# A two-pass hybrid decoder layer on eight cores: lower bounds in new places, keys of two tiles turned together, and another order of TensorE's work in the second pass

**Profiler page.** The page is one execution under the profiler, slowest core; times in us unless marked ns, Lnnn a source line. Parts: engine busy times, 40 slices in busy tenths (PEclk is TensorE's granted clock), DMA queues, the critical chain, the costliest instruction groups (busy, mean ns, idle before and its releaser), DMA issues.

```text
span 747.3 us, 11380 instructions; the slowest of 8 cores (744.1 to 747.3 us)
## 1 busy us (share of the span) xinstructions
PE 729.5 (98%) x4397; PEld 638.0 (85%) x4397; DVE 449.3 (60%) x720; ACT 397.2 (53%) x589; POOL 163.7 (22%) x201
## 2 busy tenths in 40 slices
PE   5999899999999999999999999999999999999998
PEld 4777799999989887888888888888889899988996
DVE  4797746766675584564645545466777666564531
ACT  4666544443433265765757575667544656454330
POOL 1012557525253302223131322132400000000000
PEclk9999999999999999999999999999999999999999
DMA  8976575453544396566608051625236577645511
GB/s 220 279 229 200 133 248 171 127 172 125 146 152 127 110 300 192 149 170 182 184 25 216 28 156 55 157 61 162 103 128 212 184 259 234 226 144 195 177 50 56
DMA packets 57829, 120.32 MB, mean 161 GB/s; under 512 B 4016, under 2 KB 32944, under 8 KB 55856
## 3 DMA queue, kind: packets, MB, share of 16 engines
q1 hardware_dynamic: 57776, 119.59, 53.2%
HBM read 104.83 MB, written 14.75 MB: 160 GB/s over the span
## 4 chain that ended last, share of the span: by engine, by line
PE 86%; DMA 5%; DVE 3%; POOL 2%; ACT 1%; issue 1%; SPq 1%; DVEq 0%; ACTq 0%; POOLq 0%
PE banks L116 19%; PE banks L118 19%; PE banks L117 19%; PE banks L1901 4%; PE banks L1900 4%; PE banks L1898 4%; PE banks L1799 3%; PE banks L1813 2%; DMA r_spare<-in_weights 2%; PE banks L535 2%; PE banks L1787 2%; PE banks L1766 2%; PE banks L1790 2%; DVE w_lo L266 1%; PE banks L1820 1%; DMA p_x_tok<-in_x_tok 1%
## 5 line engine op out<-in xcount | busy, mean ns | idle before, releaser
L116 PE MATMUL banks<-w_hi,x_hi 128*128 128x512 f32 (+1 forms) x632 | 225.4, 357 | 1.5 <-DVE w_lo L266 1.5
L118 PE MATMUL banks<-w_hi,x_lo 128*128 128x512 f32 (+1 forms) x632 | 221.3, 350 | 0.0
L117 PE MATMUL banks<-w_lo,x_hi 128*128 128x512 f32 (+1 forms) x632 | 221.1, 350 | 0.0
L116 PEld LDWEIGHTS banks<-w_hi,x_hi 128*128 128x128 f32 x632 | 119.3, 189 | 17.4 <-issue 1.6
L118 PEld LDWEIGHTS banks<-w_hi,x_lo 128*128 128x128 f32 x632 | 119.0, 188 | 17.1
L117 PEld LDWEIGHTS banks<-w_lo,x_hi 128*128 128x128 f32 x632 | 119.3, 189 | 15.3
L261 DVE TENSOR_TENSOR w_lo<-raw,w_hi 128x1024 fp32r<-128x1024 f32 x48 | 56.5, 1220 | 22.4 <-ACT w_hi L246 22.1
L246 ACT CAST w_hi<-raw 128x1024 fp32r<-128x1024 f32 x48 | 47.9, 1047 | 23.4 <-DMA raw<-in_weights 12.4
L313 ACT CAST x_hi<-x_raw 128x1024 fp32r<-128x1024 f32 (+1 forms) x34 | 33.9, 996 | 41.7 <-PE banks L118 36.0
L318 DVE TENSOR_TENSOR x_lo<-x_raw,x_hi 128x1024 fp32r<-128x1024 f32 (+1 forms) x34 | 46.5, 1368 | 8.0 <-ACT x_hi L313 7.9
L251 ACT ACTIVATE w_hi<-raw,w 128x512 fp32r<-128x512 f32 x56 | 36.8, 716 | 16.0 <-DMA raw<-in_weights 13.3
(11 more groups left out here) (248 smaller groups left out, 1614.1 us busy)
## 6 DMA issues: line engine op xcount, KB each, us to landing
raw<-in_weights SPq DMA_DIRECT2D x100, 512.0 KB, 5.6
x_raw<-in_x_t SPq DMA_DIRECT2D x30, 512.0 KB, 4.9
p_x_tok<-in_x_tok SPq DMA_DIRECT2D x16, 512.0 KB, 5.7
keys<-p_turned SPq DMA_DIRECT2D x16, 512.0 KB, 4.1
a_cb<-gate_sums SPq DMA_DIRECT2D x8, 1024.0 KB, 6.7
kst<-keys SPq DMA_DIRECT2D x14, 512.0 KB, 6.4
values<-p_v_stage SPq DMA_DIRECT2D x16, 256.0 KB, 3.3
a_v_raw<-values SPq DMA_DIRECT2D x4, 1024.0 KB, 10.3
```

The lines of the kernel that those rows point to most:

```text
L116: nc.tensor.matmul(out, l_hi, r_hi, start=first, stop=False)
L117: nc.tensor.matmul(out, l_hi, r_lo, start=False, stop=False)
L118: return nc.tensor.matmul(out, l_lo, r_hi, start=False, stop=last)
```

**Timings so far.**

| what | value |
|---|---|
| median of 3 runs (lowest to highest) | 752.57 us (749.32 to 812.97) |
| profiled execution, its own time | 749.09 us |
| its span on the slowest core (core 1) | 747.3 us |
| spans of the eight cores | 744.1 to 747.3 us |
| granted TensorE clock, mean of each core | 0.999 to 1.000 |
| busy share PE / DVE / ACT / POOL | 98% / 60% / 53% / 22% |
| first matmul of core 1 | 8.9 us after its first instruction |

**Computes.**

```python
h = rms_norm(x, norm1_w)
hq, hf, hi, hg, fq, fk, fv, ff = split(h @ w_in)      # 4 x 512, 3 x 512, 8 columns
# HGRN2, 4 heads: lb = lower bounds (softmax and cumulative sum over layers, less the first)
f = lb + (1 - lb) * sigmoid(hf);  k = 1 - f
S_t = diag(f_t) S_{t-1} + k_t i_t^T;  o_t = S_t^T q_t   # then rms_norm(o) * silu(hg)
# FoX, 8 heads of 64: q, k normed per head, c = cumsum(log_sigmoid(ff + bias))
p = softmax(q k^T + c_t - c_s, causal);  o = p v
x = x + concat(o_a, o_b) @ w_out
x = x + relu(rms_norm(x) @ w_up)^2 @ w_down
```

**Modification.** Nothing is computed differently; calls are put in other places, one subtraction goes to another engine, and two functions are split. `turns_at(n)` says which turns stand behind `job(FK, n)`: none for an even n below 14, those of tiles n-2 and n-1 for an odd one, that of tile n-1 for 14 and 15. ScalarE, VectorE, SP and TensorE follow it.

```diff
+    def turns_at(n):
+
+        if n >= LAST:
+            return (TURNS + n - 1,)
+        return (TURNS + n - 2, TURNS + n - 1) if n % 2 else ()
...
-            turn(TURNS + n - 1)          # so too copy_turn (ACT), low_turn (DVE), store_turn (SP)
+            for r in turns_at(n):
+                turn(r)
...                                       # ACT, end of the first pass
+        log_sigmoid()
         cut_hi(nc, act, c, HF, (0,))
-        log_sigmoid()
...                                       # DVE, first pass; weigh_heads no longer sums
+        def sum_squares(g, n):
+            i = norm_index(g, n)
+            dve.wait_ge(squared, i + 1)
             dve.wait_ge(head_rstd, 3 * i)
             nc.vector.tensor_reduce(qss[:], heads(work[:]), AX.X, ALU.add).then_inc(head_sums, 1)
...
+        cut_lo(nc, dve, c, HF0, (0, 1))
         lower_bounds()
-        lower_bounds_left()
-        cut_lo(nc, dve, c, HF0)
+        cut_lo(nc, dve, c, HF0, (2, 3))
+        weigh_heads(FQ, 0)
+        sum_squares(FQ, 0)
         output_gate(0)
         output_gate(1)
-        weigh_heads(FQ, 0)
         cut_lo(nc, dve, c, FK, (0,))
         norm_heads(FQ, 0)
         weigh_heads(FQ, 1)
+        sum_squares(FQ, 1)
         cut_lo(nc, dve, c, FK, (1,))
+        lower_bounds_left()
         norm_heads(FQ, 1)
         cut_lo(nc, dve, c, FK, (2, 3))
...
         weigh_heads(FK, 0)
+        sum_squares(FK, 0)
         cut_lo(nc, dve, c, FV, (3,))
+        weigh_heads(FK, 1)
         norm_heads(FK, 0)
-        weigh_heads(FK, 1)
+        sum_squares(FK, 1)
...
+        gate_sums()
         cut_lo(nc, dve, c, HF, (0,))
         inputs(0)
-        gate_sums()
...                                       # PE, first pass
         job(FV, 0)
+        job(FV, 1, range(DT // 2))
         turn(TURNS)
-        job(FV, 1, range(DT // 2))
...                                       # POOL, second pass
         for s in range(EARLIER):
+            decayed_key(s - 1)
             if s % 2 == 0:
                 cut_values(s // 2)
-            decayed_key(s - 1)
             low_logs(s)                   # no longer for s == EARLIER - 1
...                                       # ACT: copy_out(h - 1) goes from ahead of forget(s) to behind log_forget(s)
...                                       # DVE, second pass
+        def last_low_logs():
+
+            s = EARLIER - 1
+            dve.wait_ge(lnf_hi_done, s + 1)
+            nc.vector.tensor_tensor(lnf_lo[:, s % 2], lnf[:], lnf_hi[:, s % 2].bitcast(F32), ALU.subtract).then_inc(lnf_lo_done, 1)
...
-                score(h, 2, 3)
-                finish(h - 1)
-                score(h, 4)
+                score(h, 2, 3, 4)         # finish(h - 1) now begins the odd step
...
-                    cut_lo(nc, dve, c, OUT0, (1, 2))
+                    cut_lo(nc, dve, c, OUT0, (1,))
+                    last_low_logs()
...
         low_mix(0)
+        cut_lo(nc, dve, c, OUT0, (2,))
         score(h, 0, 1, 2)
...                                       # PE, second pass
-            if s > 2:
+            if s > 2 and s % 2 == 1:
                 half(HF, s, 0)
             gather(s - 2)
...
             elif s % 2 == 0:
-                values(h - 1, 4, 5)
                 if s == BETWEEN + 1:
                     total_between()
                 scores(h, 0, 1)
+                if s > 2:
+                    half(HF, s, 0)
                 half(HF, s, 1)
+                values(h - 1, 4, 5)
                 scores(h, 2, 3)
-                fold(h - 1)
                 half(HI, s, 0)
                 scores(h, 4, 5)
                 sums(s - 1)
                 half(HI, s, 1)
             else:
+                fold(h - 1)
                 turn(h, 0, 1)
                 half(HF, s, 1)
                 values(h, 0, 1)
                 turn(h, 2, 3)
                 half(HI, s, 0)
                 values(h, 2, 3)
                 sums(s - 1)
-                turn(h, 4, 5)
-                half(HI, s, 1)
+                half(HI, s, 1)            # at s == EARLIER - 1 as before
+                turn(h, 4, 5)
```

More of the change, by code:

```diff
@@ L672, in _ @@
             load_tokens(n + 2)
-            store_turn(TURNS + n - 1)
+            for r in turns_at(n):
+                store_turn(r)
             store_v(n)
@@ L846, in _ @@
                 cut_hi(nc, act, c, HI, (0, 1))
-            copy_turn(TURNS + n - 1)
+            for r in turns_at(n):
+                copy_turn(r)
             if part == 2:
@@ L879, in output_gate @@
             nc.vector.scalar_tensor_tensor(c.g_own[:, n], src, c.rstd[:, n:n + 1], sig[:, n], ALU.mult, ALU.mult).then_inc(c.acc_free, 1)
-            dve.wait_ge(c.acc_free, JOB[(HG, n)] + 1)
+            dve.wait_ge(c.acc_free, JOB[(HG, n)] + 1 + 1)
             by_head = c.g_own[:, n].rearrange("p (h e) -> p h e", h=HH)
@@ L1029, in _ @@
             weigh_heads(FK, n)
+            sum_squares(FK, n)
             if part in (0, 1):
@@ L1037, in _ @@
             norm_heads(FK, n)
-            low_turn(TURNS + n - 1)
+            for r in turns_at(n):
+                low_turn(r)
             if done:
@@ L1116, in _ @@
             job(FK, n)
-            turn(TURNS + n - 1)
+            for r in turns_at(n):
+                turn(r)
             if part == 2:
@@ L1308, in low_logs @@
         def low_logs(s):
-            if s < EARLIER:
+            if s < EARLIER - 1:
                 pool.wait_ge(lnf_hi_done, s + 1)
@@ L1428, in _ @@
                 if h >= 1:
-                    copy_out(h - 1)
                     forget(s)
@@ L1435, in _ @@
                     total_of_between()
+                if h >= 1:
+                    copy_out(h - 1)
                 probs(h, 0)
@@ L1655, in _ @@
             else:
+                if h >= 1:
+                    finish(h - 1)
                 low_probs(h, 0, 1)
@@ L1948, in _ @@
                 values(0, 2, 3)
+                half(HF, 2, 0)
                 turn(0, 4, 5)
-                half(HF, 2, 0)
             elif s % 2 == 0:
-                values(h - 1, 4, 5)
                 if s == BETWEEN + 1:
@@ L1970, in _ @@
                 sums(s - 1)
-                turn(h, 4, 5)
-                half(HI, s, 1)
+                if s == EARLIER - 1:
+                    turn(h, 4, 5)
+                    half(HI, s, 1)
+                else:
+                    half(HI, s, 1)
+                    turn(h, 4, 5)
         h = FH - 1
```

**After the run.** Change in run time: -0.42%.

The changed kernel takes 747.28 us (median of 9 runs) where the kernel before takes 750.11 beside it; the ratio is 0.9958, with a 95% interval of 0.9944 to 0.9973. By the ratio that is 3.2 us less (2.0 to 4.2 by the interval), faster by four tenths of a per cent, and inside the two per cent that the prediction called no change. Its profiled execution takes 745.72 us; 745.1 was predicted. The median lies inside the forecast's range of 743 to 748, but just above the 743.8 to 747 that its chance of 0.62 stood on, and it is the figure of rival 1, 747.3. But both figures were reckoned from the profiled execution's 749.09: as gains they are 4.0 and 1.8, and the interval holds the first and, narrowly, not the second.

A forecast was written before the change was run, and what follows sets the result against it. TensorE, busy 98% of the span, bounds it; only a few us of waits can go. Slowest core 4.4 us less, 4.0 after 0.4 for even steps: 749.09 to 745.1 us; range 743 to 748, 743.8 to 747 at chance 0.62.

The forecast's parts named there:

- rival 1: End of the first pass's head: FV's last weights land when they did, gains become a longer wait; 747.3 us, chance 0.20.
- HF0 and the turn of FQ 0: Head, core 1: lower bounds in new places remove PE's waits at these two places, 0.79 and 1.17 us.
- FV's last pair: Head, core 1: landing and low part both move 2.7 us earlier; 0.7 gained, bounds 0 and the whole 1.77.
- The head: Start of the first pass: removed waits give 3.7 us on core 1 and 2.6 on core 4.
- The gate: Log sigmoid and gate sums earlier: core 4's wait of 0.4 plus 0.27 goes, 0.67 us; no wait on core 1.
- Pairs: Keys of two tiles turned, copied and stored together: gain priced at 0, or 0.5 us if turns cost PE.
- Rival 3: PE loses more at changes between transposes and products than the rows show: 1.6 us more gained, 743.5; chance 0.08.
- Even steps: Second pass, six even steps made tight by the new order: 0.4 us allowed as loss, bounds 0 and 5.8.
- The margin of 0.2: Start of second-pass even steps: VectorE's low part ready 2.1 us after half(HI), PE needs it at 2.3.
- The last logs: Last low part of the logs moved from POOL to VectorE: wait of 1.4 us goes, 0.6 returns, gain 0.8.
- The sum of core 1: Core 1's span: 747.3 less 3.7 for the head and 0.8 for the last logs, 742.8 us.
- have less to go: Cores that began at 744 us have less to lose and less to go, so they would not be slowest.

The follow-up runs named there:

- e7_single: The changed kernel with each tile's keys turned, copied and stored by themselves again; 747.11 us, ratio to the kernel before 0.9965.
- e6_late: The changed kernel with two extra VectorE fills ahead of the last low parts of six odd steps; 1.0024 of the kernel before.
- e5_logs: The changed kernel with the last low part of the logs on POOL again, OUT0's cut back ahead of it; 747.96 us, 0.9980 of the kernel before.
- v2_keys_tokens: The changed kernel with kst's last load earlier on SP and HI's weight loads spread over the loop's turns; 744.68 us, 0.9936 of the kernel before.
- e3_second: The kernel before with the second pass's edits alone; 789.26 us against 791.15 for the kernel before, at a lowered clock.

**Why the prediction was right, and where it was not.**

The forecast of 745.1 is 0.6 from the profiled execution's 745.72; by the ratio the change gave 3.2 (2.0 to 4.2) where 4.0 was worked out. The mechanism is the predicted one: the waits of the head, of the gate and of the last logs are gone. That the number came so close is in part luck, since errors of opposite sign lie in it.

- **HF0 and the turn of FQ 0**: gone as worked out, and the low part of FK's third pair came at 60.43 where 60.9 was worked out.
- **FV's last pair** was mis-sized: 0.7 of 1.77 was taken as gained, but core 1 got the whole wait, 1.62 from start to start (the 0.27 that the prediction adds to every wait was 0.12 at this one). The pair was taken up 5.3 us earlier (71.39 to 66.11), though the instruction that frees its buffer moved by 3.2: the step that moved landing and low part by one and the same 2.7 failed. It is not so on every core: core 3, which did not wait here before, now waits 1.6, and in e7_single core 7 waits 1.7. Rival 1, weights at the end of the head, is what that one core shows in each execution; why it is that core stays open.
- **The head** lost 4.8 us between matmuls on core 1 and now loses none (3.7 predicted). Core 4 gained 2.1, and 0.57 at the gate: 2.7 against 2.6.
- **The gate** as predicted: 0.4 and 0.27 on core 4.
- **Pairs**: priced at 0, measured as 0 (e7_single). Rival 3 has nothing for it.
- **Even steps**: 0.4 was allowed for and not needed. Between 305 and 505 us core 1 loses 0.3 less between its matmuls than before; no run takes that apart. The margin of 0.2 was right, and four steps are exposed, not six (e6_late).
- **The last logs**: 0.8 predicted, 0.9 found (e5_logs).
- **The sum of core 1** is where the prediction failed: 742.8, or 743.2 with the allowance for the even steps, and 744.0 was measured. It carried the head's gain to the end with nothing in between. The wait for `kst`, 0.5 before, was left out, and it grew from 0.63 to 2.09 us lost; HF's first product lost 0.70 more. On cores 5 and 7 the tokens' wait of 0.7 and 0.9 came too. That the cores which began at 744 "have less to go" failed with it: core 5 kept 743.8 of 744.1. Core 7, at 747.1 before and not worked out, came to 744.0 as well. Of core 1's 5.7 (4.8 and 0.9), 2.2 went back to these two waits.
- **What cancelled**: the sum lacks some 1.9 of core 1's gains (1.1 in the head, 0.1 at the end, 0.7 in the steps) and some 2.7 of its losses (the 2.2 above, and 0.5 by which the first 30 us of this execution, with the first weights, ran later). With the gains counted in full the forecast would have been 2.7 too low.

v2_keys_tokens shows that the late transfers were the missing term: with the loads in another order the kernel is 1.9 faster.

**What to carry to other kernels.**

Where compute is brought forward by some microseconds, list the transfers between there and the end and ask of each what it is queued behind: here waits for late transfers, that for a small load behind a large one above all, took back 2.2 of a gain of 5.7 us. Price waits of half a microsecond for a transfer that are there already, since a gain ahead of them can go into them. A margin is best tested by using it up, as in e6_late, and read from start to start.

**What the hardware showed.**

- An issue on SP mostly takes 0.3 to 0.8 us in the rows shown, and 4.35 for the 256 KB of values at 268.14, behind 512 KB loads that had not landed (the weights' load ahead of it took 10.5 us to land). Everything behind it on SP waited.
- The two `kst` loads of 64 KB landed 7.0 us (median) after their issue where they were behind the 1 MB of `a_cb`, and 4.4 us after it where they were ahead, in v2_keys_tokens.
- In e3_second, whose head is that of the kernel before, the granted clock is 0.88 between 30 and 88 us on core 1, and the head's waits, which cost this core 4.8 us at a clock of 1.00, are not there at all: at that clock an edit that removes them has nothing to gain.
- Two POOL instructions that overlapped VectorE's cuts took 2.59 instead of 1.27 (e5_logs) and 1.79 instead of 0.52 (the changed kernel), and ended 1.13 and 0.32 after the cuts.
